# An encoder layer in which four position-half output products move into the attention loop

### What does this kernel compute?

```python
h = x @ w_in                                   # q | k | v | f, 1024 tokens in two sequences of 512
attn = windowed_gqa(q, k, v, rel_table, sink)  # 8 heads, 2 kv heads, blocks of 128 queries
four = fourier_mix(f, w_f)                     # Re(DFT over positions and channels), then 128x128 maps
mix  = concat(rms_norm(attn, g_attn), rms_norm(four, g_four)) @ w_o
x = layer_norm(ALPHA * x + mix)
x = layer_norm(ALPHA * x + conv_ffn(x))        # gated, width-3 depthwise conv, D_FF = 2816
```

### What was edited?

Three orders change in the attention stage. VectorE makes the first two logits of unit 1 ahead of the low parts four_low(6) and st_low(11); ScalarE makes st_high(11) ahead of four_high(7); the split of the last q tile, proj_high(11) and proj_low(11), comes one step earlier in the loop of unit 1. The semaphores of f_hi and odd_out become one, f_out, with counts.

The position products of groups 0 to 3 come behind the values of units 11 to 14 instead of in the loop of the last two units and later, the one of group 4 directly behind those of unit 15; from then on each comes two groups ahead. The first two (EARLY = 2) share one PSUM bank and are scaled by rf at once (`early_four`) into acc; the bias that was added with them is added by GpSimd to the residual instead. The weights' first half is split in units 3, 4, 5 and 10 instead of 3, 4, 10 and 12.

```diff
--- before.py
+++ after.py
@@ -69,7 +69,18 @@
 STAT_BLOCKS, NORM_BLOCKS = (2, 4, 5, 6), (3, 5, 6, 7)
 
 
-WO_UNITS = (3, 4, 10, 12)
+WO_UNITS = (3, 4, 5, 10)
+EARLY = 2
+
+
+def freq_count(n):
+
+    return n + 1 if n < 2 else 2 * n
+
+
+def odd_count(n):
+
+    return min(2 * n + 3, 16)
 
 
 def key_blocks(blk):
@@ -155,7 +166,7 @@
 
 
 def four_bank(g):
-    return (1, 2, 5)[(g + 1) % 3]
+    return 5 if g < EARLY else (5, 2, 1)[(g - EARLY) % 3]
 
 
 
@@ -376,12 +387,12 @@
         set_hi, set_lo, ab_lo_done, sink_ready = [sem(n) for n in (
             "set_hi", "set_lo", "ab_lo_done", "sink_ready")]
 
-        bf_done, X_hi_done, X_lo_done, s1_ps, f_hi, f_lo, s2_ps, odd_out, four_out, mf_lo, sq_done, sqf_done, ss_ps, var_mix, rstd_mix = [sem(n) for n in (
-            "bf_done", "X_hi_done", "X_lo_done", "s1_ps", "f_hi", "f_lo", "s2_ps", "odd_out", "four_out", "mf_lo", "sq_done", "sqf_done", "ss_ps",
+        bf_done, X_hi_done, X_lo_done, s1_ps, f_out, f_lo, s2_ps, four_out, mf_lo, sq_done, sqf_done, ss_ps, var_mix, rstd_mix = [sem(n) for n in (
+            "bf_done", "X_hi_done", "X_lo_done", "s1_ps", "f_out", "f_lo", "s2_ps", "four_out", "mf_lo", "sq_done", "sqf_done", "ss_ps",
             "var_mix", "rstd_mix")]
 
-        s_ps, logit_done, sink_set, ex_done, p_ready, pt_ps, pt_hi, pt_lo, pv_done, o_sq, o_lo, sqa_done = [
-            sem(n) for n in ("s_ps", "logit_done", "sink_set", "ex_done", "p_ready", "pt_ps", "pt_hi", "pt_lo", "pv_done", "o_sq",
+        early_out, s_ps, logit_done, sink_set, ex_done, p_ready, pt_ps, pt_hi, pt_lo, pv_done, o_sq, o_lo, sqa_done = [
+            sem(n) for n in ("early_out", "s_ps", "logit_done", "sink_set", "ex_done", "p_ready", "pt_ps", "pt_hi", "pt_lo", "pv_done", "o_sq",
                              "o_lo", "sqa_done")]
 
         wo_hi, wo_lo, wf_ps, wa_ps, w_free, gb_ready, xn_ready, x0_ready, x1T_ps, y1_done, x1_lo = [sem(n) for n in (
@@ -744,7 +755,12 @@
             pool.wait_ge(wo_lo, 16)
             for t in range(TB):
                 pool.wait_ge(xn_ready, t + 1)
-                pool.tensor_tensor(resid[:, t, :], resid[:, t, :], gain_bc[:], ALU.mult).then_inc(x0_ready, 1)
+                if t < EARLY:
+                    chain.mark(pool.tensor_tensor(resid[:, t, :], resid[:, t, :], gain_bc[:], ALU.mult))
+                    chain.settle()
+                    pool.tensor_tensor(resid[:, t, 0:512], resid[:, t, 0:512], bias_bc[:, 0:512], ALU.add).then_inc(x0_ready, 1)
+                else:
+                    pool.tensor_tensor(resid[:, t, :], resid[:, t, :], gain_bc[:], ALU.mult).then_inc(x0_ready, 1)
             for t in range(TB, TT):
                 pool.wait_ge(xn_ready, t + 1)
                 residual(acc[:, t, :])
@@ -1037,11 +1053,11 @@
                 t, h = GROUPS[g]
                 b, tok = t // TB, slice(t % TB * P, (t % TB + 1) * P)
                 if g == 0:
-                    pe.wait_ge(logit_done, 63)
-                elif g == 1:
                     pe.wait_ge(pt_lo, pt_before(12))
-                elif g == 2:
-                    pe.wait_ge(logit_done, 64)
+                elif g <= EARLY:
+                    pe.wait_ge(early_out, g)
+                elif g <= EARLY + 2:
+                    pe.wait_ge(logit_done, g + 60)
                 else:
                     pe.wait_ge(w_free, g - 2)
                 for k in range(4):
@@ -1057,8 +1073,10 @@
                     pe.wait_ge(pt_lo, pt_before(UNITS))
                     pe.wait_ge(logit_done, 64)
                     pe.wait_ge(o_lo, PAIRS.index((t % TB, b)) + 1)
-                elif g == 3:
-                    pe.wait_ge(o_lo, 8)
+                else:
+                    pe.wait_ge(w_free, g - 2)
+                    if g == 3:
+                        pe.wait_ge(o_lo, 8)
                 for k in range(4):
                     pe.wait_ge(wo_lo, 8 * h + 4 + k + 1)
                     last = mm3(ps[:, attn_bank(g), :], mah[b][:, k, tok], mal[b][:, k, tok], woh[2 * h + 1][:, k, :], wol[2 * h + 1][:, k, :],
@@ -1119,12 +1137,12 @@
                         scores(n + 2, j)
                     if 1 <= j <= len(key_blocks(unit(n)[0])):
                         turn_probs(n, j - 1)
-                    if n >= UNITS - 2 and j == 1:
-                        out_four(n - UNITS + 2)
                 if n:
                     weigh_values(n - 1)
+                if n >= UNITS - 4:
+                    out_four(n - UNITS + 4)
             weigh_values(UNITS - 1)
-            out_four(2)
+            out_four(4)
             out_attn(0)
             attn_square_sums()
             out_attn(1)
@@ -1143,10 +1161,11 @@
                 last.then_inc(x1T_ps, 1)
 
             for g in range(3, 16):
-                out_four(g)
                 for k in X1_BLOCKS.get(g, ()):
                     turn_x1(0, k)
                 out_attn(g)
+                if g + EARLY < 16:
+                    out_four(g + EARLY)
             turn_x1(0, 7)
 
             xs_hi = {1: x1h0[:, 0:4], 2: x1h0[:, 4:8], 3: b22h, 4: t_high[4], 5: t_high[1], 6: t_high[2], 7: t_high[3]}
@@ -1204,6 +1223,7 @@
             pe.wait_ge(w_free, 14)
             for k in range(KT):
                 plain(0, 0, k, k == 0, k == KT - 1)
+            pe.wait_ge(w_free, 15)
             for k in range(KT):
                 turn_x1(1, SEQ1[k])
                 plain(0, 1, k, k == 0, k == KT - 1)
@@ -1440,7 +1460,7 @@
             wi_low(15)
 
             def freq_low(n):
-                dve.wait_ge(f_hi, n + 1)
+                dve.wait_ge(f_out, freq_count(n))
                 lo_part(Fl[:], ps[:, n % 2, :], Fh[:], f_lo)
 
             def four_mix(n):
@@ -1448,7 +1468,7 @@
 
 
                 y, even, odd = mixed[n % 2], ps[:, 6 + n % 2, 0:256], odd_rows[n % 2][:]
-                dve.wait_ge(odd_out, n + 1)
+                dve.wait_ge(f_out, odd_count(n))
                 if n >= 2:
                     dve.wait_ge(sq_done, n - 1)
                 dve.tensor_tensor(by_freq(y[:, 0:256]), by_class(even), by_class(odd), ALU.add).then_inc(four_out, 1)
@@ -1518,6 +1538,15 @@
                 cols = slice(blk * P, (blk + 1) * P)
                 lo_part(mal[b][:, :, cols], ps[:, 6 + e % 2, :].rearrange("p (j q) -> p j q", j=GRP), mah[b][:, :, cols], o_lo)
 
+            def early_four(g):
+
+                t, h = GROUPS[g]
+                cols = slice(512 * h, 512 * h + 512)
+                dve.wait_ge(wf_ps, g + 1)
+                if g == 0:
+                    dve.wait_ge(rstd_mix, 1)
+                dve.tensor_scalar(acc[:, t, cols], ps[:, four_bank(g), :], rf[:, t:t + 1], None, ALU.mult).then_inc(early_out, 1)
+
             def wo_low(p, k):
                 dve.wait_ge(wo_hi, 4 * p + k + 1)
                 gain = V_GMIX + (4 if p % 2 == 0 else 0) + k
@@ -1530,10 +1559,10 @@
                 logits(0, j)
                 if j == 2:
                     four_mix(7)
+            logits(1, 0)
+            logits(1, 1)
             four_low(6)
             st_low(11)
-            logits(1, 0)
-            logits(1, 1)
             four_low(7)
             proj_low(10)
             logits(1, 2)
@@ -1544,7 +1573,9 @@
                 for j in range(GRP):
                     if n + 2 < UNITS:
                         logits(n + 2, j)
-                    if n == 1 and j == 2:
+                    if n >= UNITS - 3 and n < UNITS - 3 + EARLY and j == 0:
+                        early_four(n - UNITS + 3)
+                    if n == 1 and j == 1:
                         proj_low(11)
                     if j == 1 and n >= 4 and n % 2 == 0:
                         attn_low(n // 2 - 2)
@@ -1567,10 +1598,13 @@
                 cols = slice(512 * h, 512 * h + 512)
                 dve.wait_ge(wf_ps, g + 1)
                 if g == 0:
-                    dve.wait_ge(rstd_mix, 1)
+                    dve.wait_ge(early_out, EARLY)
                     dve.wait_ge(rstd_mix, 2)
+                elif g == EARLY:
                     dve.wait_ge(gb_ready, 1)
-                if t < TB:
+                if g < EARLY:
+                    pass
+                elif t < TB:
                     chain.mark(dve.scalar_tensor_tensor(out=acc[:, t, cols], in0=ps[:, four_bank(g), :], scalar=rf[:, t:t + 1],
                                                         in1=bias_bc[:, cols], op0=ALU.mult, op1=ALU.add))
                 else:
@@ -2033,13 +2067,13 @@
                 act.wait_ge(s1_ps, n + 1)
                 if n:
                     act.wait_ge(s2_ps, n)
-                copy(Fh[:], ps[:, n % 2, :], f_hi)
+                copy(Fh[:], ps[:, n % 2, :], f_out)
 
             def odd_high(n):
                 act.wait_ge(s2_ps, n + 1)
                 if n >= 2:
                     act.wait_ge(four_out, 3 * (n - 1))
-                copy(odd_rows[n % 2][:, 1:256], ps[:, 2 + n % 2, 1:256], odd_out)
+                copy(odd_rows[n % 2][:, 1:256], ps[:, 2 + n % 2, 1:256], f_out)
 
             def four_high(n):
```

(5 more changed lines are left out.)

### What did one profiled run look like?

How to read it: one execution, slowest core, us unless ns; L and a number is a source line. 1 busy time by engine, 2 the same in 40 slices (tenths; PEclk the granted TensorE clock), 3 DMA queues, 4 the chain that set the end, 5 groups by cost and what they waited for, 6 DMA issues and landing times.

```text
span 974.2 us, 12198 instructions
## 1 busy us (share of the span) xinstructions
PE 951.8 (98%) x4442; PEld 790.5 (81%) x4442; DVE 791.9 (81%) x1159; ACT 489.2 (50%) x740; POOL 277.6 (29%) x261
## 2 busy tenths in 40 slices
PE   7999998999999999999999999999999999999996
PEld 6888887787888788888888888888888878888885
DVE  6675587895796799888888897898978779997698
ACT  6575576897303664455445445544555565333200
POOL 2400326775860000001101100100000199790032
PEclk9999999999999999999999999999999999999998
DMA  9335144808231224555563654655526895564212
GB/s 315 93 67 173 28 126 154 278 1 232 114 131 44 87 68 108 133 145 119 119 172 95 143 144 105 155 137 119 137 81 236 346 353 189 195 233 173 108 66 108
DMA packets 110811, 142.08 MB, mean 146 GB/s; under 512 B 21163, under 2 KB 72319, under 8 KB 110752
## 3 DMA queue, kind: packets, MB, share of 16 engines
q1 hardware_dynamic: 104352, 129.69, 40.0%
q0 software_dynamic: 5184, 9.44, 7.2%
q10 hardware_dynamic: 1216, 2.17, 0.7%
HBM read 112.18 MB, written 47.97 MB: 164 GB/s over the span
## 4 chain that ended last, share of the span: by engine, by line
PE 81%; DVE 7%; ACT 4%; issue 3%; DMA 3%; SPq 1%; POOL 0%; DVEq 0%; ACTq 0%; POOLq 0%
PE ps L793 26%; PE ps L795 26%; PE ps L794 26%; DMA db_raw<-in_w_down 2%; ACT prob L2092 1%; DVE prob L1507 1%; DVE bn L1289 1%; DVE acc L1854 1%; DVE pTl L1286 1%; ACT pTh L1904 1%; PE ps L1142 1%; PE ps L828 1%; DVE db_lo L1286 1%; DMA acc<-in_x_prompt 0%; SPq L598 0%
## 5 line engine op out<-in xcount | busy, mean ns | idle before, releaser
L793 PE MATMUL ps<-db_hi,ga_hi 128*128 128x512 f32 x252 | 98.2, 390 | 0.5 <-DVE db_lo L1286 0.5
L795 PE MATMUL ps<-db_hi,ga_lo 128*128 128x512 f32 x252 | 98.1, 389 | 0.0
L794 PE MATMUL ps<-db_lo,ga_hi 128*128 128x512 f32 x252 | 98.1, 389 | 0.0
L793 PE MATMUL ps<-x1h,wa_hi 128*128 128x512 f32 x192 | 75.6, 394 | 0.0
L2214 ACT ACTIVATE hc<-U,taps 128x512 f32<-128x512 f32 x60 | 48.7, 813 | 53.5 <-DVE U L1689 41.4
L795 PE MATMUL ps<-x1h,w_lo 128*128 128x512 f32 x192 | 74.8, 389 | 0.0
L794 PE MATMUL ps<-x1l,wa_hi 128*128 128x512 f32 x192 | 74.7, 389 | 0.0
L1904 ACT ACTIVATE ga_hi<-ga_raw 128x1536 fp32r<-128x1536 f32 x21 | 31.3, 1491 | 66.0 <-DMA db_raw<-in_w_down 29.5
L2219 ACT ACTIVATE hc<-hc 128x512 f32<-128x512 f32 x44 | 27.9, 633 | 70.8 <-DVE hc L1706 70.8
L738 POOL TENSOR_TENSOR acc<-acc,gain_bc 128x1024 f32<-128x1024 f32 x12 | 37.9, 3158 | 82.7 <-ACT bias_bc L1904 82.7
L1286 DVE TENSOR_TENSOR ga_lo<-ga_raw,ga_hi 128x1536 fp32r<-128x1536 f32 x21 | 48.0, 2284 | 15.4 <-ACT ga_hi L1904 15.4
(11 more groups left out here) (321 smaller groups left out, 2962.3 us busy)
## 6 DMA issues: line engine op xcount, KB each, us to landing
w_raw<-in_w_up SPq DMA_DIRECT2D x44, 512.0 KB, 4.8
ga_raw<-gs_scratch SPq DMA_DIRECT2D x21, 768.0 KB, 4.7
ts_scratch<-in_w_down SPq DMA_DIRECT2D x12, 768.0 KB, 15.2
gs_scratch<-gsum SPq DMA_DIRECT2D x9, 1024.0 KB, 4.6
db_raw<-ts_scratch SPq DMA_DIRECT2D x12, 768.0 KB, 6.0
db_raw<-in_w_down SPq DMA_DIRECT2D x9, 768.0 KB, 7.7
ts_scratch<-in_w_down POOLq DMA_DIRECT2D x18, 256.0 KB, 5.0
gs_scratch<-gated SPq DMA_DIRECT2D x9, 512.0 KB
```

The lines of the kernel that those rows point to most:

```text
L793: pe.matmul(out, whi, xhi, start=start, stop=False, skip_group_check=onto)
L794: pe.matmul(out, whi, xlo, start=False, stop=False, skip_group_check=onto)
L795: return pe.matmul(out, wlo, xhi, start=False, stop=stop, skip_group_check=onto)
```

### How long did it take before?

| what | us |
|---|---|
| measured time, median of 3 | 976.9 |
| the profiled execution's own time | 976.0 |
| its span | 974.2 |
| TensorE busy | 951.8 |
| VectorE busy | 791.9 |
| ScalarE busy | 489.2 |
| GpSimd busy | 277.6 |
| TensorE idle, 145 to 150 us | 1.33 |
| TensorE idle, 160 to 165 us | 1.86 |
| TensorE idle, 220 to 225 us | 1.18 |
| TensorE idle, 230 to 410 us | 0 |
| start to start of two 128x512 matmuls in an output product | 0.23 |

### What did the forecast say?

TensorE was taken as the bound, never idle from 230 us on, so any wait of its own there adds to the time. Terms: -3.5 + 3.0 + 2.2 = +1.7 us, giving 978.6 us, between 975.0 and 981.5.

### Faster or slower?

New time over old: 1.004, so close to no change.

The changed kernel takes 980.6 us (median of 5, 979.7 to 981.3) against 976.1 us before (median of 5 on the same chip): ratio 1.004, 95% interval 1.0028 to 1.0051. It is slower by 4.5 us. The forecast was 978.6, counted as 1.7 us on top of 976.9, so the difference is 2.8 us larger than forecast and the time 2.0. The profiled execution took 981.3 us, its span is 979.5 (974.2 before).

What follows compares the result with a forecast made beforehand.

Steps and rivals of the forecast that it cites:

- That this product would wait: Fifth position product behind the last values: waits for woh1F's low parts, ending at 5.8 instead of 2.8: +3.0 us.
- What the later stage adds: GpSimd's chain starts 6.3 us later, fourth rstd about 293; first x1 turn waits up to 3.0 us more, counted 2.2.
- What the change removes: Attention stage: TensorE's waits for negm, the last q tile and the last-but-one probabilities shrink or go: -3.5 us.
- The 1.2 us wait for probabilities: TensorE's wait for the last-but-one probabilities is filled by output products: 1.2 us removed.
- The three reordered waits: Early attention waits: reordered DVE and ACT work removes nearly all of negm's and about half of q's: about 2.3 us.
- The q wait: TensorE's early wait for the last q tile, 1.9 us at its longest: about half was to go.
- the waits for logits: TensorE's early wait for negm, 1.3 us at its longest: nearly all was to go.

### Why was the prediction right, and where it was too small?

The kernel became 4.5 us slower (980.6 against 976.1 us) because the fifth position product stands directly behind the last products of the attention with the values, ahead of the low parts of its own weights: TensorE stands idle for 2.7 us and then runs 3.4 us at half clock. Moved behind the next three attention products, and with all else of the change kept, the kernel took 976.6 us against 976.5 before: that one line is worth 4.2 us.

**That this product would wait: right, and well sized for the idle part.** It belongs to the second half of the columns, whose low weight parts VectorE makes only after the last attention block. The forecast put the last low part 5.1 us behind the values and counted 3.0 us; in the trace that part ends 5.1 us behind the start of the last values' matmul, and TensorE is idle for 2.7.

**What the wait costs: a missing term.** The forecast counted it at full clock. In the trace the granted clock fell to 0.50 some 0.6 us after work resumed and stayed there about 3.4 us; the product took 4.4 us instead of 2.7, so 1.7 us more: 4.4 us for the whole step where 3.0 were forecast. With 24 transposes put into the wait the clock stayed at 1.00 and the product took 3.0 us. The time of that run did not show the gain (981.2 us): in its profile waits of the FFN's down products, 1.9 us longer than in the changed kernel's, took it back. A wait of 3.8 us put at this place into the kernel before cost 5.6 us in the median, with the same fall in its trace. The Trainium skill, TensorE: Matmul & The Clock Gate, section "Wait — 56ns, not 53.3ns?", gives 426.7 ns from start to start for 512 columns at the lower clock; the trace agrees, with 0.43 us.

**What the later stage adds: near in size by a miscount, wrong in form.** The step said that GpSimd's chain, started later and with two half additions more, would deliver the fourth rstd (the factor that normalises a tile) at about 293 us, that the norm behind it would end near 295, and that the first x1 turn (the transposes of the normalised tiles) would be reached at about 292 and wait some 2.2 us for it. The 292 counts two position products more ahead of that turn; by the order of the program and in both traces there is one more (12 instead of 11), so it should have been about 290. With that, the same reckoning gives a wait of up to 5.3 us and a time of up to 981.7. That the 2.2 us lay close to what was measured is luck. The rstd ended at 292.7 us, as reckoned, and its norm at 293.6, but the turn, at 294.4, did not wait for it: two position products had already waited 0.8 and 0.9 us for a free PSUM bank. VectorE frees the banks, and it was itself held 1.1 us for an rstd. Its norm of a tile, 0.81 us where GpSimd does nothing, took 1.65 to 2.87 us beside GpSimd's work (1.14 before). That fits what the Trainium skill, SBUF — State Buffer, section "SBUF: two separate sides", says of these two engines: they share a pair of ports, and where VectorE's instruction runs in a two-port mode, or has two SBUF inputs against a GpSimd instruction that reads SBUF, whichever starts first holds the pair for its whole instruction while the other is blocked. No run here isolates it, nor shows the mode of the norm. The two waits for banks, 1.7 us together, follow from the stall: with the fifth product moved back, GpSimd's residual work began at 247.2 instead of 254.4 us, and no wait for a bank was left. They stayed when the stall was only filled with transposes.

**What the change removes: right in kind, too large.** 3.5 us were forecast; the trace shows 2.6 by the last values, with the two extra products allowed for. The 1.2 us wait for probabilities went, as forecast. The three reordered waits alone brought 976.5 down to 975.1 us: 1.4, where 2.3 were forecast. The q wait fell by 1.1 us, but the waits for logits only by 0.4 in all: the one of 1.3 us went, as forecast, but a new one of 0.75 us came 13 us later, and for such a return the forecast had no term.

**The sum.** -2.6 + 2.7 + 1.7 + 1.7 = +3.5 us. The first FFN matmul comes 4.2 us later; the 0.7 between is partly in starts like the one behind each wait (0.31 to 0.33 us to the next matmul instead of 0.23) and partly in pieces that were not taken apart. The down products added 0.6 us of waiting in that profile, which other kernels show at 0.5 to 3.0 and which is not put down to the change.

**What stays open.** Without the stall, the change (976.6 us, or 976.0 with the later products one group ahead) is no faster than before, and slower by 1 to 1.5 us than the reordered waits alone (975.1), though its profiled execution took 974.2 us with a span equal to theirs (972.4). That profile is the fastest of twelve executions. The clock could be the difference: it stayed at 1.00 in that profile up to the last few microseconds, and fell twice in another, of a kernel with the same order up to there. The mean granted clock of each execution speaks for it: with the fifth product moved back the two at 0.997 and 0.998 took 974.2 and 974.9 us, the ten at 0.993 to 0.995 took 976.1 to 977.6, while 29 executions of the kernel before lie at 0.995 to 0.999. With the later products one group ahead the same split is weak (975.5 to 976.0 us at 0.998, 975.5 to 977.2 at 0.993 to 0.995). No run holds the clock there, so this stays a correlation.

### What carries over to other kernels?

Before a product is moved ahead, look up when each of its operands is made, its weights' low parts too, on the engine that makes them: the row of the producer gives the wait. Price a wait of TensorE of several microseconds with what the granted clock does behind it; here 3.8 us cost 5.6. Count from the program's order how many products really stand ahead of the point that waits; one product too many hid 2.7 us of waiting here. And a stall on the engine that sets the pace also starts the helpers' chains later, so waits further on may vanish with it.

### What did the runs show of the hardware?

The granted clock fell to the lower level behind waits of 2.7 and 3.8 us, and with the first of these filled by 128-column transposes it did not. A single wait of 1.9 us, ended at 164.2 us in the kernel before, left it at 1.00. It also fell where TensorE had stood still for 1.5 us between 160 and 163 us, and once behind only 0.2 us of waiting and the sixteen one-column sums, near 242 us, while another profile with the same order up to there kept 1.00 in both places. Each fall lasted about 3.4 us. Executions of one kernel differ (974.2 to 977.6 us in twelve, the two fastest with the highest mean granted clock), and a single profile can flatter it by 2 us.
